# A two-layer RWKV and attention trunk: when VectorE and GpSimd do the norms beside TensorE's matmuls

### Which function is being tuned?

```python
def rms_norm(x, g):
    y = x * lax.rsqrt(jnp.mean(x * x, axis=-1, keepdims=True) + RMS_EPS)
    return y * g

def reference(x, ...):                 # x: (8, 2048, 1024) float32
    for l in range(2):
        h = rms_norm(x, norm_g[l, 0])
        if l == 0:
            h = rwkv7_time_mix(h, ...)              # with low-rank weights w_decay1/2, a1/2, g1/2; ends in @ w_o
        else:
            h = swa_sink_attention(h, k_sh, v_sh, ...)
        x = x + rms_norm(h, norm_g[l, 1])
        h = conv_ffn(rms_norm(x, norm_g[l, 2]), ...) # @ w_up (1024 -> 5632), convolution of width 3, gelu(a) * u, @ w_down
        x = x + rms_norm(h, norm_g[l, 3])
        if l == 0:
            k_sh, v_sh = shared_kv(x, kv_g, w_kv)
    return x
```

### What was edited?

It makes four edits. The low-rank weights are split (times mu and 1 - mu) on GpSimd ahead of four other loads and without the wait for the first tile's norm; buffers are moved for that. At the start of the first FFN, GpSimd's norm of tile 2 comes behind VectorE's scalings of tiles 0 and 1, and then, with tile 3's, one chunk at a time in the up blocks 0 to 14, the updates in blocks 1 to 15; ScalarE makes tile 3's rstd in block 7. The second scalings of both FFNs move from blocks 28-43 to 21-36. In attention the scaling of tile 1 is split in two over units 0 and 1, its keys move from unit 0 to unit 2, its values and first query from unit 1 to 3, and the updates from units 0-7 to 2-9. In the last norm of each FFN's second half the eighth down block runs its two tiles one after the other, and the end of the kernel has 10 of 16 norms on GpSimd and 6 as two operations of VectorE.

```diff
 # rwkv, GpSimd
         def low_rank():
-            w.wait_ge(v_h, 8)
-            e.dma_start(... wd2a2, g2w: four loads ...).then_inc(d_l2, 16)
             w.wait_ge(d_lw, 48)
...
         low_rank()
+        outer_loads()          # w.wait_ge(v_h, 8) and the four loads
         first_delta(0)
 # tail, TensorE
+    zbank = lambda tg: 6 if tg == 3 else 4 + tg % 2
                 if n == 2:
-                    w.wait_ge(a_zl, 4)
+                    w.wait_ge(a_zl, 3)
+            if hf == 1 and oc == 7:
+                for g in range(2):
+                    for kk in range(22):
+                        if g == 1 and kk == 12: down_stat(l, hf, 6)
+                        if g == 1 and kk == 18: down_stat(l, hf, 7, 0, 1)
+                        ins = e.matmul(down_bank(hf, oc, g), wdn[oc % 2][:, kk, :], G[:, kk, g * 512:(g + 1) * 512],
+                                       start=kk == 0, stop=kk == 21)
+                    ins.then_inc(p_d7 if g == 0 else p_dn, 1)
+                return
...
-                if l == 0:
+                if l == (2 if t == 0 else 0):
                     att_keys(t + 1, 0)
                     att_keys(t + 1, 1)
-                if l == 1:
+                if l == (3 if t == 0 else 1):
                     att_values(t + 1, 0)
 # tail, ScalarE
+                    if l == 0 and hf == 0 and n == 7: z_rstd(3)
-                    if hf == 0 and n == n0 + 17:
-                        pre_rstd(l, 2)
-                        pre_rstd(l, 3)
+                    if hf == 0 and n in (19, 27): pre_rstd(l, 2 + (n - 19) // 8)
...
         pre_rstd(0, 1)
-        z_rstd(3)
 # tail, VectorE
+        def last(g, oc):
+            w.wait_ge(a_dr, 6 + g + 1)
+            e.scalar_tensor_tensor(O(1, oc, g), O(1, oc, g), k.pcol(7, oc), r[g], ALU.mult, ALU.mult).then_inc(v_lo, 1)
+            w.wait_ge(v_lo, 3 * g + oc - 4)
+            e.tensor_tensor(X(2 + g, oc), X(2 + g, oc), O(1, oc, g), ALU.add).then_inc(v_ly, 1)
...
-                    if hf == 0 and 2 <= n < 10:
-                        if l == 0:
-                            z_update(3, n - 2)
-                        else:
-                            att_update(3, n - 2)
-                    if hf == 0 and n1 <= n < n1 + 16: scaled(l, 2 + (n - n1) // 8, (n - n1) % 8)    # n1 = 28
+                    if l == 0 and hf == 0 and 1 <= n < 16: z_update(2 + n // 8, n % 8)
+                    if l == 1 and hf == 0 and 2 <= n < 10: att_update(3, n - 2)
+                    if hf == 0 and 21 <= n < 29: scaled(l, 2, n - 21)
+                    if hf == 0 and 29 <= n < 37: scaled(l, 3, n - 29)
...
-        for oc in range(3):
-            z_update(2, oc)
         for c in range(8):
             scaled(0, 1, c)
-        for oc in range(3, 8):
-            z_update(2, oc)
+        z_update(2, 0)
         layer(0)
...
-        att_scaled(1)
         for s in range(NB + 3):
...
-            if s < 8: update(0, 1, 1, s)
+            if s < 2: att_scaled(1, 4 * s, 4 * s + 4)
+            if 2 <= s < 10: update(0, 1, 1, s - 2)
...
         for g in range(2):
-            for oc in range(8):
+            last(g, 5)
+            update(1, 1, g, 0)
+            last(g, 6)
+            for oc in range(1, 3):
                 update(1, 1, g, oc)
+            last(g, 7)
+            for oc in range(3, 5):
+                update(1, 1, g, oc)
 # tail, GpSimd
-                    if hf == 0 and n < 2:
+                    if l == 0 and hf == 0 and n < 7: z_norm(2, n + 1)
+                    if l == 0 and hf == 0 and 7 <= n < 15: z_norm(3, n - 7)
+                    if l == 1 and hf == 0 and n < 2:
                         for oc in range(4):
-                            if l == 0:
-                                z_norm(3, 4 * n + oc)
-                            else:
-                                out_norm(3, 4 * n + oc)
+                            out_norm(3, 4 * n + oc)
...
-        for tg in range(3):
+        for tg in range(2):
             for oc in range(8):
                 z_norm(tg, oc)
+        w.wait_ge(v_fh, 16)
+        z_norm(2, 0)
         layer(0)
...
         for g in range(2):
-            for oc in range(8):
+            for oc in range(5):
                 normed(1, 1, g, oc)
```

More of the change, by code:

```diff
@@ L150, in rwkv @@
     A = lambda n, dt: k.walloc(n, dt, OFF_H)
-    la = A(8 * 288, BF16).rearrange("p (k f) -> p k f", k=8)
-    lb = A(8 * 288, BF16).rearrange("p (k f) -> p k f", k=8)
+    tok = [A(1536, BF16).rearrange("p (x n i) -> p x n i", x=3, n=8) for _ in range(3)]
     wd2a2 = A(1024, BF16)
@@ L178, in rwkv @@
     A = lambda n, dt: k.walloc(n, dt, ASZ)
-    tok = [A(1536, BF16).rearrange("p (x n i) -> p x n i", x=3, n=8) for _ in range(5)]
+    la = A(8 * 288, BF16).rearrange("p (k f) -> p k f", k=8)
+    lb = A(8 * 288, BF16).rearrange("p (k f) -> p k f", k=8)
+    tok += [A(1536, BF16).rearrange("p (x n i) -> p x n i", x=3, n=8) for _ in range(2)]
+    at_raw = k.wtop
     ab = [A(1024, BF16).rearrange("p (n t) -> p n t", n=8) for _ in range(4)]
@@ L204, in rwkv @@
     scm = A(512, BF16)
-    raw = k.bf(OFF_Z, 8 * 288).rearrange("p (k f) -> p k f", k=8)
+    raw = k.bf(at_raw, 8 * 288).rearrange("p (k f) -> p k f", k=8)
     X = lambda tg, c: k.xT[:, tg, c, :]
@@ L914, in low_rank_loads, with outer_loads @@
             e.dma_start(out=raw[:, :, 128:288], in_=rows(d["g1"][:, :])).then_inc(d_lw, 16)
-        def low_rank():
+        def outer_loads():
             w.wait_ge(v_h, 8)
@@ L923, in low_rank @@
             e.dma_start(out=g2w[0:32, 1, :], in_=d["g2"][128:160, :]).then_inc(d_l2, 16)
+        def low_rank():
             w.wait_ge(d_lw, 48)
@@ L998, in tail @@
     ox = k.f32(RO, 8 * 512).rearrange("p (c t) -> p c t", c=8)
-    sq_ox = k.bf(RO, 16 * 512).rearrange("p (s c t) -> p s c t", s=2, c=8)
     osq = [k.bf(RR + 1024 * i, 512) for i in range(4)]
@@ L1051, in tail @@
     O = lambda hf, oc, g: of[hf][:, oc, :] if g == 0 else ox[:, oc, :]
-    sqs = lambda l, tg, c: hF[0][:, c, tg * 512:(tg + 1) * 512] if tg < 2 else sq_ox[:, tg % 2, c, :]
+    sqs = lambda l, tg, c: hF[tg // 2][:, c, (tg % 2) * 512:(tg % 2 + 1) * 512]
     rr = lambda l, tg: rs if l == 1 and tg < 2 else r[tg % 2]
@@ L1073, in tail @@
     p_up, a_cv, v_c1, v_hc, v_cv, a_ge, g_G = (k.sem(n) for n in ("p_up", "a_cv", "v_c1", "v_hc", "v_cv", "a_ge", "g_G"))
-    p_dn, v_do, a_dq, p_ds, a_dl, a_dr, g_dm, v_dx, d_y = (
-        k.sem(n) for n in ("p_dn", "v_do", "a_dq", "p_ds", "a_dl", "a_dr", "g_dm", "v_dx", "d_y"))
+    p_dn, p_d7, v_do, a_dq, p_ds, a_dl, a_dr, g_dm, v_dx, v_lo, v_ly, d_y = (
+        k.sem(n) for n in ("p_dn", "p_d7", "v_do", "a_dq", "p_ds", "a_dl", "a_dr", "g_dm", "v_dx", "v_lo", "v_ly", "d_y"))
     d_stg, a_stg, d_woa, g_ini, v_ini = [k.sem("d_stg0"), k.sem("d_stg1")], k.sem("a_stg"), k.sem("d_woa"), k.sem("g_ini"), k.sem("v_ini")
@@ L1090, in pre_stat @@
             w.wait_ge(a_fln, 4 * l + tg - 1)
+            if l == 0 and tg == 2:
+                w.wait_ge(a_zl, 4)
             if l == 1:
@@ L1132, in down, with down_stat @@
             ins.then_inc(p_dn, 1)
-        def down_stat(l, hf, oc):
+        def down_stat(l, hf, oc, lo=0, hi=2):
             H = 2 * l + hf
@@ L1137, in down_stat @@
             w.wait_ge(a_dl, 2 * H)
-            for g in range(2):
+            for g in range(lo, hi):
                 q = 16 * H + 2 * oc + g
@@ L1284, in z_stat @@
             w.wait_ge(a_zl, tg - 1)
+            if tg == 3:
+                w.wait_ge(a_fln, 1)
             w.wait_ge(a_zq, q + 1)
-            e.matmul(k.bank(4 + tg % 2), k.onesb, zsq[q % 2], start=oc == 0, stop=oc == 7).then_inc(p_zs, 1)
+            e.matmul(k.bank(zbank(tg)), k.onesb, zsq[q % 2], start=oc == 0, stop=oc == 7).then_inc(p_zs, 1)
         def layer(l):
-            n0 = 10
             for hf in range(2):
@@ L1293, in layer @@
                     if l == 1 and hf == 0 and n == 0: post_stat(3)
-                    if hf == 0 and n in (n0 + 8, n0 + 16): pre_stat(l, 1 + (n - n0) // 8)
+                    if hf == 0 and n in (18, 26): pre_stat(l, 2 + (n - 18) // 8)
                     if hf == 1 and n == 0: down_stat(l, 0, 7)
@@ L1297, in layer @@
                     down(l, hf, oc)
-                    if oc > 0: down_stat(l, hf, oc - 1)
+                    if 0 < oc < 7 or oc == 7 and hf == 0: down_stat(l, hf, oc - 1)
                     if l == 0 and hf == 1 and oc == 5: att_stat(0)
@@ L1310, in pe @@
         att_keys(0, 0)
-        down_stat(0, 1, 7)
+        down_stat(0, 1, 7, 1, 2)
         att_keys(0, 1)
@@ L1342, in pe @@
         layer(1)
-        down_stat(1, 1, 7)
+        down_stat(1, 1, 7, 1, 2)
     def act(e, w):
@@ L1347, in pre_square @@
             if l == 0:
-                w.wait_ge(v_zx, 8 * tg + c + 1 if tg < 2 else 32)
+                w.wait_ge(v_zx, 8 * tg + c + 1)
+                if tg >= 2:
+                    w.wait_ge(p_zo, 32)
             else:
-                w.wait_ge(v_xx, 8 * tg + 8 if tg < 2 else 32)
```

(57 more changed lines are left out.)

### Where does the old version spend its time?

One profiled execution on the slowest core, in us unless ns is written; L12 is line 12 of the kernel. 1 busy time (PEld: TensorE's weight loads), 2 busy tenths in 40 slices (PEclk: granted clock), 3 DMA queues, 4 the chain that ended last, 5 costly groups with the idle time before them and its releaser, 6 DMA issues.

```text
span 2477.9 us, 61676 instructions; the slowest of 8 cores (2455.0 to 2477.9 us)
## 1 busy us (share of the span) xinstructions
PE 2014.6 (81%) x23587; PEld 1081.7 (44%) x23840; DVE 1548.6 (62%) x2247; ACT 1128.2 (46%) x1754; POOL 1045.0 (42%) x1052
## 2 busy tenths in 40 slices
PE   4577677767777777497999999968888799999993
PEld 1345455545554455343444444434444344444441
DVE  5565766676567566259781695277767587439824
ACT  4355455545554555164641455224546455234411
POOL 3334354534543545346440573170433354228514
PEclk7798899988998898598999999989999899999997
DMA  6121021201211111142444456310001044446542
GB/s 176 33 41 28 15 42 28 41 15 29 41 28 27 29 28 24 35 149 51 77 71 71 73 95 140 68 30 6 1 1 18 14 77 69 73 74 128 88 81 80
DMA packets 48111, 136.15 MB, mean 55 GB/s; under 512 B 8112, under 2 KB 8112, under 8 KB 46544
## 3 DMA queue, kind: packets, MB, share of 16 engines
q0 software_dynamic: 38320, 99.76, 23.9%
q1 hardware_dynamic: 9504, 32.43, 3.8%
HBM read 223.53 MB, written 8.39 MB: 94 GB/s over the span
## 4 chain that ended last, share of the span: by engine, by line
PE 44%; DVE 5%; issue 3%; ACT 3%; DMA 1%; POOL 1%; DVEq 0%; ACTq 0%; POOLq 0%
PE pp L1116 20%; PE pp L1130 12%; PE pp L1213 2%; PE pp L1278 2%; PE pp L1193 2%; ACT arena L1429 1%; PE pp L1247 1%; DVE arena L1578 1%; DVE arena L1545 1%; DMA arena<-w_down 1%; PE pp L1233 1%; DVE arena L1600 1%; DVE arena L1584 1%; DVE arena L1552 1%; PE pp L1164 1%
## 5 line engine op out<-in xcount | busy, mean ns | idle before, releaser
L1116 PE MATMUL pp<-arena 128*128 128x512 bf16 x2761 | 609.8, 380 | 19.0 <-DVE arena L1545 10.9
L1116 PEld LDWEIGHTS pp<-arena 128*128 128x128 bf16 x2816 | 275.0, 98 | 352.3 <-issue 25.9
L1750 POOL TENSOR_TENSOR arena<-arena 128x1024 bf16<-128x1024 f32 x88 | 221.3, 2514 | 243.9 <-DVE arena L1556 124.6
L1374 ACT ACTIVATE arena<-pp,par_sb 128x1024 f32<-128x1024 f32 x176 | 211.3, 1202 | 235.1 <-PE pp L1116 228.7
L1130 PE MATMUL pp<-arena 128*128 128x512 bf16 x1380 | 310.3, 382 | 7.3 <-DMA arena<-w_down 5.7
L1552 DVE SCALAR_TENSOR_TENSOR arena<-pp,par_sb,arena 128x1023 f32<-128x1023 f32 x176 | 225.1, 1279 | 102.9 <-ACT arena L1374 102.3
L265 PE MATMUL pp<-arena 128*128 128x512 bf16 x674 | 215.2, 438 | 65.1 <-DVE arena L694 33.6
L1554 DVE SCALAR_TENSOR_TENSOR arena<-pp,par_sb,arena 128x1022 f32<-128x1022 f32 x176 | 225.5, 1281 | 18.7 <-DVE arena L1552 0.5
L1130 PEld LDWEIGHTS pp<-arena 128*128 128x128 bf16 x1408 | 138.2, 98 | 175.4 <-issue 12.1
L894 POOL TENSOR_TENSOR arena<-arena 128x128 f32<-128x128 f32 x128 | 53.5, 418 | 355.2 <-DVE arena L778 355.1
L1573 DVE COPY arena<-pp 128x512 f32<-128x512 f32 x64 | 41.2, 686 | 254.3 <-PE pp L1130 254.3
(11 more groups left out here) (230 smaller groups left out, 4176.9 us busy)
## 6 DMA issues: line engine op xcount, KB each, us to landing
arena<-w_up POOLq DMA_DIRECT2D x176, 256.0 KB, 4.8
arena<-w_rkv POOLq DMA_DIRECT2D x32, 768.0 KB, 7.8
arena<-w_down POOLq DMA_DIRECT2D x32, 704.0 KB, 6.4
arena<-x SPq DMA_DIRECT2D x8, 2048.0 KB, 21.8
y<-arena SPq DMA_DIRECT2D x32, 256.0 KB, 3.2
arena<-w_q SPq DMA_DIRECT2D x16, 256.0 KB, 3.9
arena<-w_o_rwkv POOLq DMA_DIRECT2D x1, 2048.0 KB, 13.9
arena<-w_kv SPq DMA_DIRECT2D x8, 256.0 KB, 5.0
```

Of the source, the lines that this page charges most:

```text
L1116: ins = e.matmul(pair(hf, n)[:, g * 512:(g + 1) * 512], wup[slot(n)][:, kk, :], hF[hf][:, kk, g * 512:(g + 1) * 512], start=kk == 0, stop= ...
L1374: e.activation(cv[n % 4], pair(hf, n), AF.Identity, bias=cb(l, ch), scale=cw(l, 2, ch)).then_inc(a_cv, 1)
L1750: e.tensor_tensor(G[:, i, :], cv[b], cv[b + 1], ALU.mult).then_inc(g_G, 1)
```

### How fast was the old version?

| | before |
|---|---|
| time, median of 3 (range) | 2471.5 us (2470.93 to 2475.26) |
| profiled execution: its time; span of its slowest core | 2479.39 us; 2477.9 us |
| spans of all cores | 2455.0 to 2477.9 us |
| busy TensorE / VectorE / ScalarE / GpSimd | 2014.6 / 1548.6 / 1128.2 / 1045.0 us |
| chain that ended last: TensorE, VectorE, ScalarE | 44%, 5%, 3% of the span |

### Did it help?

New time over old: 0.9969, so close to no change.

| | before | after |
|---|---|---|
| time, median of 8 | 2474.44 us | 2466.84 us |
| ratio after to before (95% interval) | | 0.9969 (0.9958 to 0.9981): 7.6 us faster, 4.7 to 10.4 |
| profiled execution: its time; slowest core's span | 2479.39; 2477.9 us | 2465.71; 2464.2 us |

The account below looks back on a forecast made before the run. The prediction held that the kernel waits on VectorE where the change acts. It summed 8 (FFNs) + 6 (attention) + 7 (end) = 21 us, from 2471.5 to 2450 us, between 2439 and 2464.

Parts of the forecast that it names:

- 8 us in the FFNs: FFNs: up blocks starting 9 us earlier, 4 us lost again, 3 us from the second scalings; net 8 us.
- the price of an update of VectorE beside GpSimd's norms: First FFN's up blocks: a residual update takes about 0.7 us alone, up to 1.6 beside GpSimd's norms; TensorE may lose 4 us.
- The start of the first FFN: First FFN: scalings at some 0.7 us each start up blocks 9 us earlier; updates in fifteen blocks may cost TensorE 4 us.
- The forecast's strongest rival: First FFN: updates under GpSimd's norms, over 4 us a block, and later outer loads eat the gains; 2478 us, slower 0.05.
- The second scalings: Last up blocks of both FFNs: without these scalings, gated products and first down load come earlier; 3 us over both layers.
- Attention: Attention: first maxima and softmaxes go among the eight scalings, VectorE's work unchanged, only its waits recovered; 6 us.
- The end: Kernel's end: GpSimd keeps ten norms, about 16 us, and the first group's statistic is ready before the last matmul; 7 us.
- The low-rank weights: Low-rank split: it waits for g1's DMA, so can't begin much earlier; outer loads follow under the mixing; 0 us.

### Why was the prediction too large?

The kernel became 7.6 us faster (4.7 to 10.4), from 2474.44 to 2466.84 us; forecast were 21 us and 2450, the sum of 8 us in the FFNs, 6 in attention and 7 at the end. The direction was right, the size not. The step that failed is the price of an update of VectorE beside GpSimd's norms at the start of the first FFN: forecast were up to 1.6 us and a loss of 4 us, measured were up to 3.9 us and a loss of 14.9. That is 10.9 us more lost than forecast.

**The start of the first FFN: forecast 9 us gained and 4 given back, measured 9.1 gained and 14.9 given back.** The gain came. With GpSimd's norm of tile 2 out of the way the eight scalings of tile 1 took 5.39 us in place of 9.40, and from the end of the output projection to TensorE's first matmul on tile 1 it was 10.9 us in place of 20.0. The loss was mis-sized. The forecast let an update of VectorE beside GpSimd's norms take up to 1.6 us, the pace at the end of the kernel, where 16 norms and 16 updates go by turns at 1.6 us a pair, and from that let TensorE lose 4 us. Under the up blocks eight of the sixteen updates took 1.6 to 3.9 us, four of them 3.7 to 3.9: each of these four met the start of a norm, and was held over two norms of 1.28 us with a weight load between them. A meeting of that kind made two up blocks take 9.76 us in place of 7.07, and TensorE waited 14.5 us for convolutions.

Two runs show it. With this part of the change put back alone, the stretch from the last output-projection matmul to the last up block took 177.2 us in place of 183.0 (177.4 before the change), and the kernel came to 0.9927 of before in place of 0.9969. With all of the change kept, but the updates reading one operand from PSUM in place of SBUF (the residual then gets other numbers), each update took 0.74 us and the stretch 168.1 us, 14.9 less. So the main cause of the small gain is that VectorE's updates read two SBUF tensors while GpSimd's norms read SBUF too, not the number of operations on VectorE, nor ScalarE's switches between Ln, Exp and Gelu, which that run kept. The forecast's strongest rival, that VectorE holds TensorE through these fifteen blocks, is what came, though by held updates and not by an even 4 us a block; the other gains kept the kernel ahead.

The Trainium skill has the rule: by its page "SBUF — State Buffer", section "Who interferes with whom", a VectorE instruction with two SBUF inputs contends with a GpSimd instruction that reads SBUF, while one with at most one SBUF input, outside VectorE's two-port modes, does not. The trace agrees: 0.74 us with one SBUF tensor, up to 3.90 with two. The section "SBUF: two separate sides" of that page of the Trainium skill lets an instruction be blocked for the whole of the other's; here an update was held over two, 3.89 us from its start to its end.

**The second scalings: forecast 3 us over both layers, measured 6.8.** Moving them out of the last up blocks frees VectorE there, the gated products follow, and the first down load is issued 6.9 us before the last up block ends in place of 4.4: TensorE's pause ahead of the first down block fell from 2.7 to 0.6 us in layer 0 and from 2.8 to 0.2 in layer 1, where the first half took 238.0 us in place of 242.8. With this move alone undone the two layers' first halves took 2.1 and 4.7 us more. The forecast was right in kind and too small. Together with the net loss of 5.6 us at the start of the first FFN, the FFNs' first halves gave 2.1 us (2.7 lost in layer 0, 4.8 saved in layer 1) where the forecast had 8.

**Attention: forecast 6 us, measured 6.2.** From the first scores to the last output projection the stretch fell from 327.2 to 321.0 us, and with this part alone put back it was 327.2. The reason given holds: VectorE's work stayed the same, and TensorE's wait of 12.87 us for the scalings of tile 1 was filled in part; the waits for the keys fell from 21.0 to 7.7 us, and some 5 us of that came back as later waits.

**The end: forecast 7 us, measured 6.7, by luck.** The forecast had the norms start earlier, because the first tile's statistic is ready before the last matmul, and GpSimd's 26 us of norms fall to 16. But ScalarE, in program order, did the second tile's square and a table load first, so that the norms began 4.4 us after the last matmul in place of 5.1, and VectorE's last operation came only 2.5 us earlier (29.6 us after the last matmul in place of 32.1). So the way that was forecast gives 2.5 us; the other 4.2 us come from GpSimd, and the forecast didn't have them. GpSimd's drain, an instruction of its sequencer at the end of the program, takes 8.72 us from its last operation on. Before, GpSimd's last norm was almost the last operation of all, and the drain, not the output's transfer, set the end: the last y had landed 5.0 us earlier. Ending GpSimd's share early puts the drain under VectorE's last operations. With a one-column memset on GpSimd behind VectorE's last operation the end of the otherwise unchanged kernel moved from 33.2 to 38.8 us behind the last matmul.

**The low-rank weights: forecast 0, measured 0.** The forecast said that the split can't begin much earlier. It began at 38.00 in place of 42.43 us on the profiled cores, as the weight g1 had landed earlier, but the first low-rank matmul, which needs the four loads now issued behind it, came at 55.72 in place of 53.08, and the first key projection at 78.1 in place of 77.6 us (medians over the cores). The edit alone, in the kernel before, took 2473.97 and 2477.33 us, within what that kernel takes.

**What stays open.** By stretches of the median core, without the RWKV part, the change is worth some 13 us: 2.1 + 6.2 + 6.7, less 2.2 in small stretches (the start, the output projection and the FFNs' second halves, 0.4 to 0.7 each). Taking each core's RWKV stretch off its span says the same: 1506.1 us before and 1493.6 after (medians), and every core after (1492.9 to 1498.3) lies below every core before (1504.7 to 1512.3). The ratio says 7.6, 10.4 at most. The metric is the slowest of eight cores, and their spans lay over 21 us in the profile after, most of it from the RWKV stretch (950 to 970 us from core to core, with the same code before). That the missing 5 us lie there is likely, but no run shows it.

### What carries over to other kernels?

Before work of VectorE and GpSimd is interleaved, ask of each pair whether VectorE's operation reads two SBUF tensors while GpSimd reads SBUF, and price the meeting by the whole of what GpSimd does next, not by an average of a stage where the two take turns; with one operand in PSUM the update here ran at its 0.74 us beside the norms. An operation that is put into a loop at the pace of TensorE has to fit that pace in its worst case, since one late convolution stopped the matmuls here for 2.69 us. And look at what is last in the program: GpSimd, whose drain is 8.72 us long, should be given its last work early.

### What did the runs show of the hardware that had not been expected?

GpSimd's drain at the end of the program took 8.72 us on every core of every run (8.84 where its last operation was the late memset), whether or not other engines still worked. The four updates that were held longest are recorded from 0.06 to 0.22 us before the norm that held them. They didn't get in between two norms of GpSimd that lay 0.55 us apart, with the issue of a load between them, but an update did follow a single norm by 0.6 us (2.05 us in all); at the end of the kernel, where the norms stand back to back, the two engines took turns at 1.6 us. What decides between the two is not shown by these runs.
